# The opening of a two-layer hybrid encoder kernel: the first modulation quarter summed by TensorE alone, half of the second too, and the fourth by VectorE alone

## The diff under test

Quarter 0: TensorE takes all eight k-tiles (two before), in four calls of `quarter_rows` with the spread between the second and the third; there is no `quarter_sums(0)`, and VectorE takes none. Quarter 1: VectorE takes k-tiles 0 to 3 and TensorE 4 to 7, after `quarter_sums(1)`; before, ScalarE and GpSimd took three and VectorE five. Quarter 2: ScalarE and GpSimd take three (four before) and VectorE five. Quarter 3: VectorE takes all eight (five before). The first pair of `h` goes through the six tiles in an order of its own, `first_pair`, with the sums and rows of quarter 1 in the middle. On ScalarE the splits of the weights and the high parts of `h` are interleaved anew.

```diff
...
 QUARTERS = 4
 HALF = SEQ // 2
 FOLD = D // 32
-OWN = (0, 3, 4, 3)
-BY_PE = (2, 3)
-PROD0 = tuple(sum(OWN[:q]) for q in range(QUARTERS))
-PADD0 = tuple(sum(max(n - 1, 0) for n in OWN[:q]) for q in range(QUARTERS + 1))
-ADAQ = (KT - len(BY_PE),) + tuple(KT - n + 1 for n in OWN[1:])
+OWN = (0, 0, 3, 0)
+BY_PE = (KT, KT // 2, 0, 0)
+ADAQ = tuple(KT - m - n + (n > 0) for m, n in zip(BY_PE, OWN))
 ADAQ0 = tuple(sum(ADAQ[:q]) for q in range(QUARTERS + 1))
 ADA0 = ADAQ0[QUARTERS]
 BANDW = 192
...
 
                 n = D // QUARTERS
                 for g in range(KT // 2):
-                    if q == 2 and 2 * g in BY_PE:
-                        sp.wait_ge(s_adap, 1)
-                    elif q == 2:
-                        sp.wait_ge(s_adau, (2, 0, 4, 6)[g])
-                    if q == 3:
-                        for k in (2 * g, 2 * g + 1):
-                            if k < OWN[1]:
-                                sp.wait_ge(s_prod, PROD0[1] + k + 1)
-                            else:
-                                sp.wait_ge(s_adau, ADAQ0[1] + k - OWN[1] + (2 if k == KT - 1 else 1))
+                    if q == 2:
+                        sp.wait_ge(s_adap, g + 1)
+                    if q == 3 and 2 * g < KT - BY_PE[1]:
+                        sp.wait_ge(s_adau, ADAQ0[1] + 2 * g + 2)
+                    elif q == 3:
+                        sp.wait_ge(s_adap, g + 3)
                     cols_ = w_ada_t[0, 2 * g:2 * g + 2, :, 0:2 * D].rearrange("k p (w n) -> p k w n", n=D)
                     for w in range(2):
                         sp.dma_start(quarter_slab[q % 2][:, 2 * g:2 * g + 2, w * n:(w + 1) * n],
...
             def add_products(q):
 
                 for k in range(1, OWN[q]):
-                    pool.wait_ge(s_prod, PROD0[q] + k + 1)
+                    pool.wait_ge(s_prod, k + 1)
                     if k > 1:
-                        pool.wait_ge(s_padd, PADD0[q] + k - 1)
-                    nc.gpsimd.tensor_tensor(scaled[0], scaled[0], scaled[2 - k % 2], ALU.add).then_inc(s_padd, 1)
+                        pool.wait_ge(s_padd, k - 1)
+                    nc.gpsimd.tensor_tensor(scaled[0], scaled[0], scaled[k], ALU.add).then_inc(s_padd, 1)
 
             for l in range(DEPTH):
                 if l == 0:
-                    for u, b in WIDE[:5]:
+                    for u, b in WIDE:
                         split_half(l, u, b, 0)
-                    add_products(1)
-                    split_half(l, 2, 1, 0)
                     add_products(2)
                     for u, b in WIDE:
                         split_half(l, u, b, 1)
-                    add_products(3)
                 for u in range(U_GA if l == 0 else 2, U_GA + 1):
                     split(l, u, 0)
                     split(l, u, 1)
...
                 pe.wait_ge(s_adau, ADAQ0[q + 1])
                 for j in range(QUARTERS):
                     last = mm(quarter_ps[q][:, j:j + 1], quarter_acc[q % 2][:, j * P:(j + 1) * P],
-                              ones[:, 0:1], q > 0, q > 0 or j == QUARTERS - 1)
-                last.then_inc(s_adam, 1)
-
-            def first_rows():
-
-                pe.wait_ge(s_cact, 1)
-                pe.wait_ge(s_ada[BY_PE[0] // 2], 32)
-                for k in BY_PE:
+                              ones[:, 0:1], q > 1 or j == 0, q > 1)
+                if q > 1:
+                    last.then_inc(s_adam, 1)
+
+            def quarter_rows(q, g):
+
+                pe.wait_ge(s_ada[q % 2 * 4 + g], 32)
+                for k in (2 * g, 2 * g + 1):
                     for j in range(QUARTERS):
-                        last = mm(quarter_ps[0][:, j:j + 1], quarter_slab[0][:, k, j * P:(j + 1) * P],
-                                  fcol[:, k:k + 1], (k, j) == (BY_PE[0], 0), False)
+                        last = mm(quarter_ps[q][:, j:j + 1], quarter_slab[q][:, k, j * P:(j + 1) * P],
+                                  fcol[:, k:k + 1], (q, k, j) == (0, 0, 0), (k, j) == (KT - 1, QUARTERS - 1))
                 last.then_inc(s_adap, 1)
 
             def half_sums(half):
...
                                   ident[0:SH, 2 * i + e:2 * i + e + 1].broadcast_to([SH, 64]), hpar[:, 2, :])
                 last.then_inc(s_ds, 1)
 
-            def wide_high(k):
-
-                for i, (u, b) in enumerate(WIDE):
+            def wide_high(k, tiles=range(len(WIDE))):
+
+                for i in tiles:
+                    u, b = WIDE[i]
                     pe.wait_ge(s_hi[b], part_count(0, u, k // BT_, b))
                     pe.wait_ge(s_hhi, k + 1)
                     mm(wide_ps[i], w_bufs(0, u, b)[1][:, k, :], h_hi[:, k, :], k == 0, False)
...
                     pe.wait_ge(s_h, k + 1)
                     mm(wide_ps[i], w_bufs(0, u, b)[1][:, k, :], h_lo[:, k, :], False, False)
 
+            def first_pair():
+
+                for k in range(2):
+                    wide_high(k, range(3))
+                for k in range(2):
+                    wide_high(k, (3,))
+                for k in range(2):
+                    wide_low_weights(k, range(2))
+                for k in range(2):
+                    wide_high(k, range(4, 6))
+                wide_low_rows(0)
+                quarter_sums(1)
+                for g in (2, 3):
+                    quarter_rows(1, g)
+                for k in range(2):
+                    wide_low_weights(k, range(2, 4))
+                wide_low_rows(1)
+                for k in range(2):
+                    wide_low_weights(k, range(4, 6))
+
             def wide_pair(q):
-
                 a, b = 2 * q, 2 * q + 1
-                tiles = range(len(WIDE) - 1 if q == 0 else len(WIDE))
+                tiles = range(len(WIDE))
                 wide_high(a)
                 wide_high(b)
                 wide_low_weights(a, tiles)
...
                 if q == 2:
                     quarter_sums(q + 1)
                 wide_low_rows(a)
-                if q == 0:
-                    quarter_sums(q + 1)
                 wide_low_rows(b)
-                for k in (a, b):
-                    wide_low_weights(k, range(len(tiles), len(WIDE)))
 
             def wide_end(i, k0):
 
...
                 last = nc.tensor.transpose(main[0][:, l * P:l * P + V_ROWS], stage_v[0:V_ROWS, l, :],
                                            ident[0:V_ROWS, 0:V_ROWS])
             last.then_inc(s_rT, 1)
-            first_rows()
+            pe.wait_ge(s_cact, 1)
+            quarter_rows(0, 0)
+            quarter_rows(0, 1)
             spread(psC0, rms, 1)
-            quarter_sums(0)
+            quarter_rows(0, 2)
+            quarter_rows(0, 3)
             pe.wait_ge(s_cols, 1)
             pe.wait_ge(s_xc, 2)
             pe.wait_ge(s_xca, 2)
-            for q in range(QUARTERS - 1):
+            first_pair()
+            for q in range(1, QUARTERS - 1):
                 wide_pair(q)
             for i in range(len(WIDE)):
                 wide_end(i, KT - 2)
...
                 act.wait_ge(s_h32, h_count(l, k, half))
                 f(h_hi[:, k, tok], h_tmp[k % 4][:, tok], ACT.Identity, bias=mod[:, l, k:k + 1]).then_inc(s_hhi, 1)
 
-            def products(q):
-
-                for k in range(OWN[q]):
+            def products(q, ks):
+
+                for k in ks:
                     act.wait_ge(s_ada[q % 2 * 4 + k // 2], (q // 2 + 1) * 32)
-                    if q > 1 and k == 0:
-                        act.wait_ge(s_adau, ADAQ0[q] - 1)
-                    if k == 3:
-                        act.wait_ge(s_padd, PADD0[q] + 1)
-                    f(scaled[2 - k % 2] if k else scaled[0], quarter_slab[q % 2][:, k], ACT.Copy, scale=fcol[:, k:k + 1]).then_inc(s_prod, 1)
+                    f(scaled[k], quarter_slab[q % 2][:, k], ACT.Copy, scale=fcol[:, k:k + 1]).then_inc(s_prod, 1)
 
             act.wait_ge(s_cact, 1)
             x_out()
-            for u, b in WIDE[:4]:
-                w_hi_half(0, u, b, 0)
+            w_hi_half(0, 0, 0, 0)
+            w_hi_half(0, 0, 1, 0)
             h_high(0, 0)
+            w_hi_half(0, 1, 0, 0)
             h_high(0, 1)
+            w_hi_half(0, 1, 1, 0)
             w_hi_half(0, 2, 0, 0)
             w_hi_half(0, 2, 1, 0)
-            products(1)
-            products(2)
+            products(2, range(2))
             h_high(0, 2)
             h_high(0, 3)
+            products(2, range(2, 3))
             for u, b in WIDE:
                 w_hi_half(0, u, b, 1)
-            h_high(0, 4)
-            h_high(0, 5)
-            products(3)
-            h_high(0, 6)
-            h_high(0, 7)
+            for k in range(4, KT):
+                h_high(0, k)
             act.wait_ge(s_small, 16 * N_SMALL)
             f(hpar[:, 3, :], hpar[:, 1, :], ACT.Exp).then_inc(s_ea0, 1)
             for i, (u, b) in enumerate(WIDE):
...
                 for n, k in ks:
                     dve.wait_ge(s_ada[q % 2 * 4 + k // 2], (q // 2 + 1) * 32)
                     part = quarter_slab[q % 2][:, k]
```

(26 more changed lines are left out.)

## What the kernel has to compute

```python
def _layer(x, mod, norm_w, w_in, ...):
    shift, scale, gate = jnp.split(mod, 3, axis=-1)
    h = _rmsnorm(x, norm_w) * (1.0 + scale[:, None]) + shift[:, None]
    proj = h @ w_in
    # splits of proj go to windowed attention (A), trailing pooling (B) and a Mamba-2 scan (C)
    ...
    merged = g[:, :, 0] * (ya @ w_pa) + g[:, :, 1] * (yb @ w_pb) + g[:, :, 2] * (yc @ w_pc)
    return x + gate[:, None] * (merged @ w_out)

def reference(x, c, w_ada, b_ada, ...):
    c_act = jax.nn.silu(c)
    for l in range(DEPTH):                     # DEPTH 2, x is 512 x 1024
        mod = c_act @ w_ada[l] + b_ada[l]      # (1024) @ (1024, 3072)
        x = _layer(x, mod, ...)
    return _rmsnorm(x, final_norm_w)
```

## The kernel as it stood

| | |
|---|---|
| median of 3 runs | 1145.28 us (1143.53 to 1145.81) |
| profiled execution | 1143.7 us, span 1141.9 us |
| TensorE busy | 1117.4 us, 98% of the span |
| VectorE, ScalarE, GpSimd busy | 660.1, 529.8, 566.4 us |
| chain that ended last | TensorE 90%, GpSimd 4%, VectorE 2% |

### Its profile

How to read it: one execution, slowest core, us unless ns; L and a number is a source line. 1 busy time by engine, 2 the same in 40 slices (tenths; PEclk the granted TensorE clock), 3 DMA queues, 4 the chain that set the end, 5 groups by cost and what they waited for, 6 DMA issues and landing times.

```text
span 1141.9 us, 15266 instructions
## 1 busy us (share of the span) xinstructions
PE 1117.4 (98%) x5843; PEld 920.5 (81%) x5843; DVE 660.1 (58%) x823; ACT 529.8 (46%) x928; POOL 566.4 (50%) x409
## 2 busy tenths in 40 slices
PE   6999999999999999999999999999999999999996
PEld 5778888888888888887898788888788887888885
DVE  4716456579887546336870635665988854131375
ACT  5544366655445533223463535656545453232234
POOL 5535444445535546555814363444445535454464
PEclk8999999999999999999999999999999999999998
DMA  9656432235442455653303463224433523443332
GB/s 320 205 140 198 120 86 82 81 104 138 120 127 75 131 176 176 205 164 100 106 20 99 144 202 93 75 75 121 119 114 90 138 65 88 119 126 99 105 93 92
DMA packets 203337, 140.80 MB, mean 123 GB/s; under 512 B 11984, under 2 KB 191232, under 8 KB 203264
## 3 DMA queue, kind: packets, MB, share of 16 engines
q1 hardware_dynamic: 202488, 138.91, 42.0%
q10 hardware_dynamic: 776, 0.91, 0.3%
HBM read 136.64 MB, written 2.63 MB: 122 GB/s over the span
## 4 chain that ended last, share of the span: by engine, by line
PE 90%; POOL 4%; DVE 2%; SPq 1%; DMA 1%; ACT 1%; issue 1%; DVEq 0%; ACTq 0%; POOLq 0%
PE main L676 73%; PE psC L676 6%; PE psA L676 5%; PE psB L676 4%; POOL w_lo L594 3%; SPq L393 1%; DMA big<-in_w_ada 1%; PE psB L909 1%; PE psB L889 1%; DVE h_lo L1521 1%; DMA zs<-in_w_ada 0%; ACT w_hi L1089 0%; SPq L421 0%; DVE psC L1474 0%; DVE tmp L1516 0%
## 5 line engine op out<-in xcount | busy, mean ns | idle before, releaser
L594 POOL TENSOR_TENSOR w_lo<-raw,w_hi 128x512 fp32r<-128x512 f32 x344 | 509.3, 1500 | 538.6 <-ACT w_hi L1089 538.5
L676 PE MATMUL main<-h_hi,w_hi 128*128 128x512 f32 x976 | 390.0, 401 | 3.8 <-ACT h_hi L1089 2.9
L676 PE MATMUL main<-h_hi,w_lo 128*128 128x512 f32 x976 | 379.8, 390 | 0.0
L676 PE MATMUL main<-h_lo,w_hi 128*128 128x512 f32 x976 | 379.3, 390 | 0.0
L1089 ACT ACTIVATE w_hi<-raw 128x512 fp32r<-128x512 f32 x344 | 199.9, 623 | 309.6 <-PE main L676 175.0
L676 PEld LDWEIGHTS main<-h_hi,w_hi 128*128 128x128 f32 x976 | 183.6, 188 | 51.9 <-issue 11.3
L676 PEld LDWEIGHTS main<-h_hi,w_lo 128*128 128x128 f32 x976 | 183.2, 188 | 39.1
L676 PEld LDWEIGHTS main<-h_lo,w_hi 128*128 128x128 f32 x976 | 183.3, 188 | 37.8 <-issue 1.9
L1682 DVE SCALAR_TENSOR_TENSOR misc<-main,cols,misc 128x511 f32<-128x511 f32 (+2 forms) x96 | 71.9, 749 | 60.9 <-ACT misc L1089 58.3
L676 PE MATMUL main<-y_hi,w_hi 128*128 128x512 f32 x256 | 100.5, 393 | 0.0
L676 PE MATMUL main<-y_lo,w_hi 128*128 128x512 f32 x256 | 99.7, 389 | 0.0
(11 more groups left out here) (277 smaller groups left out, 1414.6 us busy)
## 6 DMA issues: line engine op xcount, KB each, us to landing
raw<-in_w_in SPq DMA_DIRECT2D x124, 512.0 KB, 3.9
xbc<-in_w_ada SPq DMA_DIRECT2D x16, 512.0 KB, 4.8
zs<-in_w_ada SPq DMA_DIRECT2D x16, 512.0 KB, 4.3
raw<-in_w_pc SPq DMA_DIRECT2D x16, 512.0 KB, 3.8
raw<-in_w_out SPq DMA_DIRECT2D x16, 512.0 KB, 3.6
zs<-in_w_ada SPq DMA_DIRECT2D x16, 256.0 KB, 7.9
xbc<-in_w_in SPq DMA_DIRECT2D x8, 512.0 KB, 7.4
big<-in_w_ada SPq DMA_DIRECT2D x16, 256.0 KB, 7.3
```

Source lines behind the costliest of these rows:

```text
L594: nc.gpsimd.tensor_tensor(lo_b[:, cut, :], raw_b[:, cut, :], hi_b[:, cut, :].bitcast(F32), ALU.subtract).then_inc(s_split[b], 2 * BT_ // kt)
L676: return nc.tensor.matmul(o, a, b_, start=start, stop=stop)
```

## Expected

TensorE was taken to bound the opening: 5.5 us for a later start, plus 3.8 us for quarter 1's k-tiles, less 1 us of waits, is 8 us, for a forecast of 1153.3 us, range 1146.8 to 1158.5.

## Timing with the edit

Slower: a run takes 0.81% more time than it did.

The changed kernel takes 1153.27 us (1151.68 to 1158.05, six runs) against 1144.09 us (1143.36 to 1145.81, six runs) for the kernel before: a ratio of 1.0081, 95% interval 1.0061 to 1.0101, so it is slower by about 9.2 us. The profiled execution took 1153.43 us, with a span of 1151.7 us.

The account below looks back on a forecast made before the run.

Parts of the forecast that it names:

- TensorE's price of a k-tile: In the opening, a k-tile of eight records costs TensorE 0.96 us at the full clock, 1.87 us at the half.
- The clock falls in quarter 0: Before 16 us, one-column matmuls bring the clock down; quarter 0 ends near 25.5 us, TensorE starts 5 to 6 us later.
- Quarter 1's four k-tiles: Inside the opening's busy stretch, quarter 1 adds four k-tiles to TensorE, 4 x 0.96 = 3.8 us.
- A second fall: In quarter 1, five k-tiles' worth of one-column work in a row may bring the clock down again, 1 to 3 us.
- the sum of 8 us: Loss in the opening: 5.5 us later start, plus 3.8 us for quarter 1, less 1 us of waits.
- Waits that go away: In the opening, waits of about 1 us between the pairs go away.
- The case in which the clock holds: Opening with the clock holding throughout: 1.7 + 3.8 - 1, less 2.2 us, a loss of about 2.3 us.
- 2.2 us off for wide matmuls that no longer run at the half clock: Between 21.7 and 26.2 us the half clock costs 2.2 us before; saved if the clock holds.

## Looking back

### Why the prediction was right

The prediction gave 1153.3 us (1146.8 to 1158.5) and slower with a chance of 0.75; measured were 1153.27 us against 1144.09 us before, a ratio of 1.0081 [1.0061, 1.0101]. That the two times agree to 0.1 us is luck: the forecast put 8 us on 1145.28 us, while the loss was 9.2 us on a kernel before that took 1144.09 us in these runs.

The main cause: TensorE bounds the opening, and the change gives it ten more k-tiles of one-column matmuls (six in quarter 0, four in quarter 1), less one sum over partitions, which is the 72 records that the page has more (5915 against 5843), and brings its clock down while it does them. The span grew by 9.8 us, all of it before the opening's end: 5.65 us by a later start of the wide matmuls, 3.78 us by quarter 1's four k-tiles and 1.5 us more by a second fall of the clock, less 1.1 us that came back, 0.7 us of it in waits. With quarter 0 divided as before (TensorE two k-tiles, VectorE six) and the rest of the change kept, the kernel took 1149.5 us; with quarter 1 left wholly to VectorE as well, 1147.1 us; the kernel before took 1145.1 us beside them.

- **TensorE's price of a k-tile.** Forecast 0.96 us at the full clock and 1.87 us at the half. Quarter 1's four took 3.78 us, 0.95 us each, with the last 0.4 us at the half clock; at the full clock alone eight records 0.112 us apart are 0.90 us. Quarter 0's last four, at the half clock, took 6.83 us, 1.71 us each. The forecast had taken the length of a group, its last record's end included, and was too high by 7% and by 9%.
- **The clock falls in quarter 0.** Forecast at about 16 us, with the quarter's end at 25.5 us and a start 5 to 6 us later. The clock fell at 14.9 us, the quarter ended at 25.0 us, and the first wide matmul came 5.65 us later. With 128 equal columns in the place of each single one the clock stayed at 1.00, the quarter ended at 19.7 us and the start came at 22.03 us instead of 27.37. With quarter 1 widened as well the quarter began as late as in the changed kernel (12.08 against 12.15 us) and the start came at 22.64 us. So 4.7 to 5.3 us of the late start is the clock, and 0.3 to 0.9 us the six k-tiles themselves: VectorE's share, the wait for it and the sum over partitions had taken nearly as long as TensorE alone at the full clock.
- **Quarter 1's four k-tiles.** Forecast 3.8 us, measured 3.78 us. Left to VectorE, they and the second fall were gone, but TensorE waited 1.31 us for the sum of quarter 1 and 1.45 us for that of quarter 3, so the stretch from the first wide matmul to the opening's end took only 2.1 us less. That kernel took 1151.2 us, which the run-to-run spread does not separate from the change's 1153.3 us.
- **A second fall.** Forecast as possible, at 1 to 3 us, and left out of the sum of 8 us. It came at 38.8 us for 3.4 us, and cost 1.7 us. In two other kernels with the same block (quarter 0 divided as before, and quarter 0 with 128 columns) it lasted 6.8 us. With the block widened to 128 columns or given to VectorE there was none at this place.
- **Waits that go away.** Forecast 1 us. In the traces 0.9 us are gone (0.51 us for `h_hi`, 0.42 us for quarter 1's sum) and 0.25 us for quarter 3's sum is new, which makes 0.7 us; another 0.4 us came back without a name.
- **What missed.** The case in which the clock holds was forecast with quarter 0 ending at 21.1 us, 8.8 us after it began, and a loss of 2.3 us in all. In the two kernels that give it 128 columns the clock did hold through the quarter, and it took 8.2 us (11.47 to 19.68 us, and 12.08 to 20.29 us), so this term was too long by 0.6 us. But that case also took 2.2 us off for wide matmuls that no longer run at the half clock, and they still did in part: the clock fell at 22.3 us in the one kernel and at 23.7 us in the other, behind the 2.35 us in which TensorE waits for `h`, for 3.4 us each. (In the kernel before it was back at 26.5 us and not at 26.2 us, so 2.4 us would have been the figure.) With both blocks widened it fell once more after the wait of 1.54 us for quarter 3's sum, and that kernel took 1151.5 us, 5.9 us above the kernel before; its traced execution holds 1.7 us of waits for `w_lo` late in the kernel, outside the opening. A division in which TensorE does this work without a loss was not found.
- **What was not foreseen.** As soon as TensorE is not late itself, it waits about 1.5 us for quarter 3's sum, which the change leaves to VectorE alone (that this division is the cause is read from the timelines; no run changed it alone): with quarter 0 divided as before and quarter 1 left to VectorE the opening still ended 1.92 us later than before, with 2.7 us of waits for VectorE's sums (1.23 us for quarter 1's, which is the test's own, and 1.50 us for quarter 3's).

The Trainium skill, "TensorE: Matmul & The Clock Gate", section "What's actually happening", knows two levels of the clock, 1.2 and 2.4 GHz, set by what the array did recently. The traces agree as to the levels: the granted clock is 0.50 or 1.00, and the figures between are stretches that hold both. The same section says that the monitor runs freely and does not start anew with the kernel; the fall at 14.9 us in one kernel and at 16.6 us in another with the same TensorE work up to there agrees with that.

### What to carry to other kernels

Before vectors are summed on TensorE with one moving column, price the block at both levels of the clock (32 records cost 3.6 us at 1.00 and 6.8 us at 0.50 here) and add what the matmuls behind it lose. Work taken off the helpers of the engine that bounds a stretch pays only if it removes a wait as long as itself: in quarter 1 a wait of 0.4 us was bought with 3.8 us of TensorE. And follow each gain to the end of the stretch, since microseconds given back to TensorE here turned partly into waits for VectorE, and behind one such wait the clock fell.

### What the runs showed of the hardware

**A matmul with 128 columns was no dearer here than one with a single column.** At the full clock 32 records took 3.63 us with one column and 3.74 us with 128, and in both they were 0.112 us apart. The weight loads beside them were busy 2.00 of 2.00 us in both, which points to them as the pace. The Trainium skill, "TensorE: Matmul & The Clock Gate", section "LDWEIGHTS (loading the stationary operand)", gives the time of a weight load as the number of its columns divided by 1.2; for 128 columns that makes an estimate of 107 ns. The spacing of 112 ns at the full clock is near it. At the half clock the records were 0.213 us apart, and there the measurement decides.

**The clock fell here while TensorE was never idle.** From 14 to 16 us the changed kernel's TensorE is busy for 2.00 of 2.00 us, in one-column matmuls, and the clock falls from 1.00 to 0.50; from 16 to 18 us it is busy throughout at 0.50. With 128 columns both stretches stand at 1.00.

**At a wait of 2.1 us in the middle of the kernel the clock fell in four traces of seven, which costs about 1.7 us.** TensorE waits there for VectorE's `folded` in every trace. In the traces of the kernel before, of the changed one and of the one with both quarters put back the clock stays at 1.00 there. In the four others it falls for 3.4 us, so the times of those four kernels may hold this loss besides what their edits did. Stretches of the changed kernel with quarter 0 divided as before:

```profile
528.00:530.00 2.00, 0.60 (x3) 0.17 (x1) 1.93 (x3) 1.15 (x2) 0.66 (x1) 1.00 0.65 238
530.00:532.00 2.00, 1.31 (x4) 1.24 (x5) 1.84 (x7) 0.00 (x0) 1.83 (x2) 0.67 0.03 12
532.00:534.00 2.00, 2.00 (x6) 1.52 (x6) 1.83 (x7) 0.00 (x0) 0.00 (x0) 0.50 0.27 94
534.00:536.00 2.00, 2.00 (x11) 1.65 (x9) 1.83 (x7) 0.00 (x0) 0.00 (x0) 0.98 0.42 168
```

The clock was at 0.50 for 3.4 us, from 530.7 to 534.1 us. Behind the opening this kernel needed 1082.2 us (1149.0 less 66.79) and the kernel before 1080.45 us, and this fall accounts for 1.7 us of the difference of 1.8 us. What decides whether it comes is open. Such falls and the moving one of quarter 0 (a start 2.4 us apart in two executions) are as large as the single parts of this change, so one execution of each kernel would not have ranked them.
